# Two-layer mixed block on one core: weight tiles split into high and low parts in two pieces, each signalled for itself

## The diff under test

ScalarE's copy of a tile becomes two copies of 1024 columns (eight blocks) each, and each counts `w_hi_done` up by one; VectorE's subtraction becomes two of 1024 columns, each waiting for its copy and counting `w_split` up by one. All values waited for on these two semaphores double. TensorE starts a tile of a common phase when its first piece is there and waits for the second before the ninth block. The paired phases at a phase's start (`in_pair`), the key and value projections, the last single tile of `m2_out` and the narrow tile of the dt projection wait for both pieces at the tile's start, and the z part waits before its first and third 512-column group. The load of the next tile waits for both pieces, as before. The first tile (`pool`) keeps its four pieces and counts by two.

```diff
--- before.py
+++ after.py
@@ -146,6 +146,10 @@
         v = self.n - back
         return v if self.r is None or not self.per else self.r * self.per + v
 
+    def parts(self, less=0):
+        v = 2 * self.n - less
+        return v if self.r is None or not self.per else self.r * (2 * self.per) + v
+
 
 @contextmanager
 def rounds(eng, n, *counts):
@@ -395,7 +399,7 @@
             g.after()
 
         def next_load(width):
-            sp.wait_ge(w_split, g.now(1))
+            sp.wait_ge(w_split, g.parts(2))
             load(width)
 
         def par_load(j):
...
@@ -481,7 +485,8 @@
         def linear_tile(name, k_chunks, outs, src_hi, src_lo, ready, base):
 
             u = g.n % 2
-            pe.wait_ge(w_split, g.after())
+            g.after()
+            pe.wait_ge(w_split, g.parts(1))
             if EMPTY[name]:
                 e = EMPTY[name]
                 pe.wait_ge(acc_free[e], fr[e].now(1))
@@ -490,11 +495,13 @@
                 for k in range(k_chunks):
                     if m == 0:
                         pe.wait_ge(ready, base + k + 1)
+                    if m * k_chunks + k == 8:
+                        pe.wait_ge(w_split, g.parts())
                     last = products(bank(2 * u + m), u * TILE + (m * k_chunks + k) * P,
                                     chunk(src_hi, k), chunk(src_lo, k), k == 0, k == k_chunks - 1)
             last.then_inc(tile_done, 1)
 
-        def half_tile(t, h, banks, k_chunks, outs, hi, lo, ready, at, by_k):
+        def half_tile(t, h, banks, k_chunks, outs, hi, lo, ready, at, by_k, rest=None):
 
             o = ((g.n + t) % 2) * TILE
             steps = [(m, k) for k in range(k_chunks) for m in range(outs)] if by_k else [(m, k) for m in range(outs) for k in range(k_chunks)]
@@ -505,6 +512,8 @@
                     at[t, h, k]()
                 if ready is not None and m == 0:
                     pe.wait_ge(ready[0], ready[1] + k + 1)
+                if rest is not None and m * k_chunks + k == 8:
+                    pe.wait_ge(w_split, rest)
                 last = products(bank(banks[m], TH, off=h * TH), o + (m * k_chunks + k) * P, halved(hi, k, h), halved(lo, k, h),
                                 k == 0, k == k_chunks - 1)
             return last
@@ -516,11 +525,11 @@
                 for t in range(2):
                     u = (g.n + t) % 2
                     if h == 0:
-                        pe.wait_ge(w_split, g.n + t + 1)
+                        pe.wait_ge(w_split, 2 * (g.n + t) + 1)
                         pe.wait_ge(acc_free[e], fr[e].n - 1 + t)
                     else:
                         pe.wait_ge(half_free, C["half"].n + t + 1)
-                    last = half_tile(t, h, (2 * u, 2 * u + 1), k_chunks, outs, hi, lo, None, at, False)
+                    last = half_tile(t, h, (2 * u, 2 * u + 1), k_chunks, outs, hi, lo, None, at, False, None if h else 2 * (g.n + t + 1))
                     last.then_inc(tile_done if h else half_done, 1)
             C["half"].after(2)
             g.after(2)
@@ -540,7 +549,7 @@
                 for t in range(2):
                     u, e = (g.n + t) % 2, EMPTY[names[t]]
                     if h == 0:
-                        pe.wait_ge(w_split, g.n + t + 1)
+                        pe.wait_ge(w_split, 2 * (g.n + t + 1))
                         if t and before:
                             pe.wait_ge(acc_free[before], freed[before][names[0]])
                         if e:
...
@@ -747,12 +757,15 @@
         starts("qproj")
         for t, banks in enumerate(((6, 7), (0, 1), (2, 3), (6, 7))):
             u = g.n % 2
-            pe.wait_ge(w_split, g.after())
+            g.after()
+            pe.wait_ge(w_split, g.parts(1))
             if t == 1:
                 pe.wait_ge(sem("v_copied"), 1)
             elif t:
                 pe.wait_ge(sem("qraw"), 2 * (t - 1))
             for m in range(2):
+                if m:
+                    pe.wait_ge(w_split, g.parts())
                 for k in range(DC):
                     if t == m == 0:
                         pe.wait_ge(h_ready, H_AT["q"] + k + 1)
...
@@ -1010,11 +1021,11 @@
 
             grp, c = divmod(i, NB)
             u = (g.n + part) % 2
-            if c == 0:
-                pe.wait_ge(w_split, g.n + part + 1)
             if part == 0 and i:
                 pe.wait_ge(sem("zt_done"), i)
             for k in range(4):
+                if c == 0 and k % 2 == 0:
+                    pe.wait_ge(w_split, 2 * (g.n + part) + k // 2 + 1)
                 kk, o = 4 * part + k, u * TILE + k * T
                 tok = slice(kk * T + c * P, kk * T + (c + 1) * P)
                 nc.tensor.matmul(bank(4), h_hi[:, tok], w_hi[:, o:o + T], start=(kk == 0), stop=False)
...
@@ -1111,8 +1123,8 @@
             act.wait_ge(raw_landed[u], C[f"land{u}"].after(16))
             if split.n >= 2:
                 act.wait_ge(tile_done, split.now() + 2)
-            nc.scalar.activation(w_hi[:, u * TILE:(u + 1) * TILE], raw[:, u * TILE:(u + 1) * TILE],
-                                 ACT.Copy).then_inc(w_hi_done, 1)
+            for o in (u * TILE, u * TILE + TILE // 2):
+                nc.scalar.activation(w_hi[:, o:o + TILE // 2], raw[:, o:o + TILE // 2], ACT.Copy).then_inc(w_hi_done, 1)
             split.after()
 
         def tiles(name, body, *counts, splits="first", then=None, last=0):
...
@@ -1839,9 +1851,11 @@
             if split.n >= total:
                 return
             u = split.n % 2
-            dve.wait_ge(w_hi_done, split.after())
-            o = slice(u * TILE, (u + 1) * TILE)
-            nc.vector.tensor_tensor(w_lo[:, o], raw[:, o], w_hi[:, o].bitcast(f32), SUB).then_inc(w_split, 1)
+            split.after()
+            for part in range(2):
+                dve.wait_ge(w_hi_done, split.parts(1 - part))
+                o = slice(u * TILE + part * TILE // 2, u * TILE + (part + 1) * TILE // 2)
+                nc.vector.tensor_tensor(w_lo[:, o], raw[:, o], w_hi[:, o].bitcast(f32), SUB).then_inc(w_split, 1)
 
         def ada_product():
 
...
```

More of the change, by code:

```diff
@@ L736, in _ @@
             if h == 0:
-                pe.wait_ge(w_split, g.n + 1)
+                pe.wait_ge(w_split, 2 * (g.n + 1))
             last = half_tile(0, h, (2, 3), DC, 2, a_hi, a_lo, (h_ready, H_AT["kv"] + h * DC), SECOND, True)
@@ L741, in _ @@
             else:
-                pe.wait_ge(w_split, g.n + 2)
+                pe.wait_ge(w_split, 2 * (g.n + 2))
                 pe.wait_ge(acc_free["dve"], freed["dve"]["kproj"])
@@ L827, in early_part @@
             t, m = divmod(p, 2)
[L828 to L831, removed]
+            pe.wait_ge(w_split, 2 * (g.n + t) + m + 1)
+            if m == 0 and t:
+                pe.wait_ge(sem("oproj_read"), t)
             last = output_part(t, m, 0, 6, (g.n + t) % 2)
@@ L852, in _ @@
         for i, t in enumerate(LATE):
-            if i >= 2:
-                pe.wait_ge(w_split, g.n + 2 + i + 1)
             if i == 2:
@@ L857, in _ @@
             for m in range(2):
+                if i >= 2:
+                    pe.wait_ge(w_split, 2 * (g.n + 2 + i) + m + 1)
                 last = output_part(t, m, 1, LATE_BANKS[i], (g.n + t) % 2, {0: UNITS - 2, 6: UNITS} if i == m == 0 else {})
@@ L869, in feature5 @@
             u = g.n % 2
-            if m % 2 == 0:
-                pe.wait_ge(w_split, g.n + 1)
+            pe.wait_ge(w_split, 2 * g.n + m % 2 + 1)
             pe.wait_ge(sem("u_ready"), m - 3 if m < 6 else m - 1)
@@ L1253, in _ @@
                 start_step(f"w_hi{grp}", ins)
-        ins.then_inc(w_hi_done, 1)
+        ins.then_inc(w_hi_done, 2)
         split.after()
@@ L2036, in pool_w_lo @@
             else:
-                dve.wait_ge(w_hi_done, split.after())
+                split.after()
+                dve.wait_ge(w_hi_done, split.parts())
             o = slice(grp * T, (grp + 1) * T)
             ins = nc.vector.tensor_tensor(w_lo[:, o], raw[:, o], w_hi[:, o].bitcast(f32), SUB)
-            ins.then_inc(sem("start_dve") if grp < 3 else w_split, 1)
+            ins.then_inc(sem("start_dve") if grp < 3 else w_split, 1 if grp < 3 else 2)
         for grp in range(4):
```

## The program it belongs to

```python
def first_block(...):
    for layer in range(2):
        h = rms_norm(x, mix_pre_g[layer])
        m = pool_mixer(h, ...) if layer == 0 else swa_sink_attention(q, kk, vv, sinks) @ w_o
        x = x + rms_norm(m, mix_post_g[layer])
        u = rms_norm(x, ffn_pre_g[layer]) @ w_in                    # 1024 -> 5632
        gate, val = split(causal_conv3(u))
        x = x + rms_norm((gelu(gate) * val) @ w_out, ffn_post_g[layer])

def second_block(...):
    for i in range(2):
        sh1, sc1, g1, sh2, sc2, g2 = split(silu(c) @ ada_w[i] + ada_b[i])
        h = modulate(rms_norm(x), sh1, sc1)
        y = s5_mixer(h, ...) if i == 0 else ssd_mixer(h, ...)       # w_in, scans or chunks, w_out
        x = x + g1 * y
        x = x + g2 * (relu(modulate(rms_norm(x), sh2, sc2) @ w1) ** 2 @ w2)
    return rms_norm(x)
```

## Baseline

| | |
|---|---|
| measured, median of 3 | 2516.69 us |
| the profiled execution: time, span | 2524.49 us, 2522.4 us |
| granted TensorE clock, mean | 0.966 |
| busy TensorE / VectorE / ScalarE / GpSimd | 2356.1 / 1435.2 / 1079.8 / 497.0 us |
| chain that ended last | TensorE 72%, VectorE 15%, ScalarE 6%, issue 4%, GpSimd 2% |
| of it: w_lo subtraction, w_hi copy | 3%, 2% |

### Its profile

How to read it: one execution, slowest core, us unless ns; L and a number is a source line. 1 busy time by engine, 2 the same in 40 slices (tenths; PEclk the granted TensorE clock), 3 DMA queues, 4 the chain that set the end, 5 groups by cost and what they waited for, 6 DMA issues and landing times.

```text
span 2522.4 us, 34211 instructions
## 1 busy us (share of the span) xinstructions
PE 2356.1 (93%) x12834; PEld 1979.7 (78%) x12834; DVE 1435.2 (57%) x1980; ACT 1079.8 (43%) x1575; POOL 497.0 (20%) x448
## 2 busy tenths in 40 slices
PE   8999998888899999869799999999999989999998
PEld 7787877766788788667588888888877768988887
DVE  5675677758477767668734423336666642542433
ACT  5553543435545334543244313325457652431331
POOL 0220232323323223225410000010023421000001
PEclk9999999899999999979999999999999899999999
DMA  5354552222235455334122222222211102222221
GB/s 199 134 184 175 182 179 96 84 67 84 87 130 189 155 182 176 148 149 151 70 91 76 100 97 87 99 75 103 89 66 47 59 34 100 84 100 97 87 100 67
DMA packets 56345, 282.48 MB, mean 112 GB/s; under 512 B 7996, under 2 KB 19008, under 8 KB 28336
## 3 DMA queue, kind: packets, MB, share of 16 engines
q1 hardware_dynamic: 34144, 213.85, 23.6%
q0 software_dynamic: 12560, 58.80, 6.7%
q10 hardware_dynamic: 9536, 8.39, 1.0%
HBM read 265.15 MB, written 15.86 MB: 111 GB/s over the span
## 4 chain that ended last, share of the span: by engine, by line
PE 72%; DVE 15%; ACT 6%; issue 4%; POOL 2%; DMA 0%; ACTq 0%; DVEq 0%; SPq 0%; POOLq 0%
PE ps L477 21%; PE ps L479 21%; PE ps L478 21%; DVE w_lo L1844 3%; ACT w_hi L1114 2%; POOL gl L2854 1%; DVE tg L1909 1%; DVE v L2485 1%; PE ps L1020 1%; POOL sqsum L2782 1%; PE ps L1051 1%; PE ps L1022 1%; PE ps L1021 1%; DVE ada_w L1852 1%; DVE x L1935 1%
## 5 line engine op out<-in xcount | busy, mean ns | idle before, releaser
L477 PE MATMUL ps<-h_hi,w_hi 128*128 128x512 f32 (+1 forms) x2016 | 744.7, 369 | 33.0 <-DVE w_lo L1844 18.9
L479 PE MATMUL ps<-h_hi,w_lo 128*128 128x512 f32 (+1 forms) x2016 | 734.1, 364 | 0.0
L478 PE MATMUL ps<-h_lo,w_hi 128*128 128x512 f32 (+1 forms) x2016 | 734.1, 364 | 0.0
L1844 DVE TENSOR_TENSOR w_lo<-raw,w_hi 128x2048 fp32r<-128x2048 f32 x193 | 442.1, 2291 | 464.6 <-ACT w_hi L1114 464.4
L1114 ACT ACTIVATE w_hi<-raw 128x2048 fp32r<-128x2048 f32 x193 | 368.9, 1912 | 388.5 <-PE ps L479 386.1
L477 PEld LDWEIGHTS ps<-h_hi,w_hi 128*128 128x128 f32 x2016 | 389.3, 193 | 100.0 <-issue 19.7
L477 PE MATMUL ps<-a_hi,w_hi 128*128 128x512 f32 (+1 forms) x1164 | 429.5, 369 | 35.3 <-DVE f L2301 14.6
L478 PEld LDWEIGHTS ps<-h_lo,w_hi 128*128 128x128 f32 x2016 | 389.4, 193 | 57.8 <-issue 1.0
L479 PEld LDWEIGHTS ps<-h_hi,w_lo 128*128 128x128 f32 x2016 | 389.2, 193 | 57.8
L478 PE MATMUL ps<-a_lo,w_hi 128*128 128x512 f32 (+1 forms) x1164 | 425.7, 366 | 0.0
L479 PE MATMUL ps<-a_hi,w_lo 128*128 128x512 f32 (+1 forms) x1164 | 425.3, 365 | 0.0
(11 more groups left out here) (395 smaller groups left out, 2717.9 us busy)
## 6 DMA issues: line engine op xcount, KB each, us to landing
raw<-weights_dram SPq DMA_DIRECT2D x161, 1024.0 KB, 4.8
ada_w<-ada_dram POOLq DMA_DIRECT2D x48, 1024.0 KB, 5.1
raw<-weights_dram SPq DMA_DIRECT2D x32, 704.0 KB, 4.0
par<-par_dram SPq DMA_DIRECT2D x8, 1152.0 KB, 7.9
par_dram<-plane POOLq DMA_DIRECT2D x10, 512.0 KB, 3.9
tab<-tab_dram SPq DMA_DIRECT2D x8, 512.0 KB, 5.7
x_tok<-x_rows_dram SPq DMA_DIRECT2D x4, 512.0 KB, 6.7
x<-x_in_dram SPq DMA_DIRECT2D x1, 2048.0 KB, 14.0
```

Of the source, the lines that this page charges most:

```text
L477: nc.tensor.matmul(dst, w_hi[:, o:o + P], rhs_hi, start=start, stop=False)
L478: nc.tensor.matmul(dst, w_hi[:, o:o + P], rhs_lo, start=False, stop=False)
L479: return nc.tensor.matmul(dst, w_lo[:, o:o + P], rhs_hi, start=False, stop=last)
L1844: nc.vector.tensor_tensor(w_lo[:, o], raw[:, o], w_hi[:, o].bitcast(f32), SUB).then_inc(w_split, 1)
```

## Measured

The kernel now needs 1.1% less time.

The changed kernel takes 2486.64 us (median of four, 2485.47 to 2491.49) against 2516.62 us (median of four): ratio 0.9888, interval 0.9875 to 0.9901. The two profiled executions span 2522.4 and 2489.8 us, 32.6 us apart; each was slower than the median of its kernel (2524.49 and 2491.49 us), that of before by more.

What follows compares the result with a forecast made beforehand. TensorE was taken to bound the kernel (2356 of 2522 us). 2516.7 - 6.5 (common matmul line) - 3.3 (z part) - 3.5 (output phase) + 2 (more instructions) = 2505.4, about 2505.5 us, range 2496 to 2515.

Steps and rivals of the forecast that it cites:

- TensorE's early start: First eight blocks could start 1.9 us earlier, 1.1 where VectorE came late: two phase starts at 1.1, z part 3.3 us.
- Steady phases gain nothing: In steady phases a tile takes TensorE about 11 us, preparation 4.2 us, so cutting the preparation moves nothing.
- the feared bubble of 0.12 us per tile: Each added wait opens 0.12 us in TensorE's matmul stream, 23 us over 193 tiles, ending at 2528 us; slower had 0.10.
- Earlier readiness: With both engines in pieces, the whole tile is ready near 3.45 us instead of 4.2, 0.75 us earlier.
- five phase starts at 0.75 us: At five phase starts, where half-width pairs ask for both pieces, TensorE's wait shortens by 0.75 us each.
- five turns at 0.75: One output phase, with copy, subtraction and accumulator's add in line on the chain: five tiles by 0.75, given as 3.5 us.
- 3.3 us were to come from the z part: In the z part, the first-piece start saves TensorE 3 x 1.1 = 3.3 us of waits.
- The cost of more instructions: Two pieces cost VectorE about 0.1 us more than one, and ScalarE 0.1 to 0.2.
- The 2 us in sum: Extra cost of pieces on some 20 links of the chain where nothing overlaps: 2 us lost.

## Looking back

### Why the prediction was too small

**The main cause of the gain.** With ScalarE's copy and VectorE's subtraction overlapped in halves, and TensorE started on the first half, weight tiles are ready earlier at the starts of phases and in the phases where these two engines set the pace. TensorE idles 20.7 us less in the two traces (166.3 to 145.6), and, as it pauses less, it loses less time at the lower of its clock levels (82.4 us on average before, 68.4 after). Each of the two gives a like share: with the two engines' pieces but without TensorE's early start the kernel took 2498.2 us, with the early start but ScalarE's copy whole 2501.2 us, with both 2486.6 us, and with only VectorE's subtraction in pieces 2515.0 us, which is not clear of the 2516.5 before. The overlap of the two engines needs both in pieces.

**Steady phases gain nothing: right.** The forecast had no gain where the preparation is hidden. In a stretch of 320 us in the first MLP, where copy and subtraction (4.2 us) hide behind a tile of about 11 us, the changed kernel takes the same time between the same two matmuls to within 0.01 us. The waits added in the middle of a tile cost nothing there either: the feared bubble of 0.12 us per tile, 23 us in all, did not appear, and no row of a trace had shown one.

**The clock was left out: the step that failed.** The sum counted idle time at its own length. The granted clock over whole executions was 0.965 to 0.969 in 13 runs of the kernel before, and 0.970 to 0.974 in 4 of the changed one. Span times (1 - clock) puts the loss at 82.4 us on average before and 68.4 us after: 14.0 us of the 29.6 us between the average spans (2515.4 and 2485.8). This reckoning is uncertain by 2 to 3 us, here and in the differences below, as it rests on four to 13 executions of each kernel. Low clock that falls into idle time costs nothing, so 14 is an upper bound; TensorE's busy time in the two traces, with the same matmuls, fell by 11.9 us (2356.1 to 2344.2). That idle time does this was shown by putting it into a stretch whose clock was full: 11 pauses of 3.72 us, 41.0 us in all, made the stretch 61.5 us longer, and each was followed by 3.4 us at a granted clock of 0.5; of 11 pauses of 2.59 us, 28.5 us in all, 4 were, and the stretch grew by 37.8 us. "TensorE: Matmul & The Clock Gate" of the Trainium skill, section Terms, puts the penalty at the throttled time multiplied by the part of the clock that is withheld, which for the lower level of 1.2 GHz against 2.4 is half. By that, 11 times 3.4 us would cost an estimated 19 us; the stretch grew by 20.5 us beyond its idle time, which agrees to within 2 us.

**Earlier readiness: the right mechanism, its size too small by almost half.** The forecast gave the overlap of the two engines five phase starts at 0.75 us and, in one output phase where copy, subtraction and accumulator's add follow each other in a ring, five turns at 0.75, 7.3 us together (five times 0.75 is 3.75, where it wrote 3.5 for the turns). With TensorE waiting for both pieces, what is left of the spans when the clock's loss is taken out is 2435.4 us with VectorE's subtraction alone in pieces and 2422.4 us when ScalarE's copy is cut too: 13.0 us. TensorE's idle time in the same two traces agrees, 163.1 and 149.3 us. The turn was sized well: it went from 8.24 to 7.46 us. What the forecast missed is VectorE's own work behind the subtraction. Besides the turns it counted only TensorE's waits for `w_lo`; at a norm, VectorE waits for ScalarE's copy twice, and its norm steps and the low parts of the activations follow. At the norm ahead of the state-space mixer its idle time fell from 1.46 to 0.60 and from 1.64 to 0.79 us. At the start of the last MLP the stretch became 2.9 us shorter, whether TensorE started early or not. There TensorE waits for the norm's sum of squares, and only 1.1 us of the 2.9 were idle time; the rest was clock. No run separates the norms from the other starts, so how much of the 13.0 us is theirs stays open.

The forecast also had no term for GpSimd. Its product in the gated FFN ends sooner behind a short piece of the subtraction, and TensorE's waits for the low part that follows (`a_lo`) fell from 7.7 to 3.2 us. They fell as far with VectorE alone in pieces, where the whole time stayed at 2515.0 us.

**TensorE's early start: the sum near, one of its terms wrong.** The forecast was 2 x 1.1 + 3.3 = 5.5 us. With TensorE made to wait for both pieces again, the span outside the clock's loss is 2422.4 us, and with the early start 2417.5: about 5 us, uncertain by 2.6. TensorE's idle time in the two traces differs by 3.7 us (149.3 and 145.6). The time measured is 11.6 us (2498.2 to 2486.6), and the rest is again clock. But 3.3 us were to come from the z part (the Mamba-2 mixer's projection to its gate z, whose tiles TensorE works through in 512-column groups), and there the idle time fell by only 0.7 us: at each of three places TensorE starts 1.1 us earlier and then waits 0.9 us for another product of VectorE, `std_diag`. With the z part alone waiting for both pieces the kernel took 2489.1 us, 2.5 us more, within the spread of the two. So that the sum comes near is in part luck, and where the other gain of the early start lies is not shown.

**The cost of more instructions: right for one tile, not shown in sum.** Two pieces cost VectorE 0.07 us and ScalarE 0.09 us more than one (2.36 against 2.29, 2.01 against 1.92), where about 0.1 and 0.1 to 0.2 were assumed. The 2 us in sum came from a guess of 20 places, and no run isolates them: with VectorE alone in pieces the span outside the clock's loss grew by 2435.4 - 2433.0 = 2.4 us, but that is net of GpSimd's relief, and TensorE's idle time in the two traces fell (166.3 to 163.1 us).

### What to carry to other kernels

Where one tile passes through two engines before TensorE can use it, cut it in pieces at the places where a wait for it ends last, and follow the engine that prepares it as well: whatever stands behind the preparation in its program order moves with it. Look also for the next wait behind the one that is shortened: in the z part it took back most of what was gained. Price idle time of TensorE by what follows it, not by its length alone: pauses of 2.6 to 3.7 us cost 1.3 to 1.5 times themselves here. Compare the busy time of TensorE in two traces with the same matmuls: here it differed by 11.9 us, through the clock, and a single trace can carry several us of luck in it.

### What was not expected of the hardware

TensorE's clock does not fall behind every pause of the same length: behind 4 of 11 pauses of 2.59 us, behind 11 of 11 of 3.72 us. Shorter ones are not safe either: behind waits of 1.5 us in the z part it fell in two of three cases. Executions of one kernel differ along with it: 13 of the kernel before lay between 2511.05 and 2523.99 us, and these two had granted clocks of 0.969 and 0.965. That the clock makes most of this spread is likely, but no run tests it.

GpSimd's product waits for VectorE's subtraction. Its timeline and VectorE's, before:

```profile
187.06 3.17 POOL L2854 TENSOR_TENSOR gl<-gl,tv 128x512 f32<-128x512 f32 x1 [1.99 <-ACT gl L1350]
```

```profile
186.82 2.28 DVE L1844 TENSOR_TENSOR w_lo<-raw,w_hi 128x2048 fp32r<-128x2048 f32 x1
```

and after:

```profile
186.11 1.87 POOL L2869 TENSOR_TENSOR gl<-gl,tv 128x512 f32<-128x512 f32 x1 [2.74 <-ACT gl L1362]
```

```profile
185.62 3.44 DVE L1858 TENSOR_TENSOR w_lo<-raw,w_hi 128x1024 fp32r<-128x1024 f32 x2
```

Before, the product ends 1.13 us after the subtraction does (190.23 and 189.10), after, it gets in behind the first piece, and the second piece waits for it: the pair takes 3.44 us, not 2.36. "SBUF — State Buffer" of the Trainium skill, section "SBUF: two separate sides", says that a VectorE operation with two inputs in SBUF and a GpSimd one that reads SBUF hold a shared pair of ports in turn, each for the whole instruction. These rows agree.
